# Prefix pairs of a hybrid GLA/short-convolution layer on eight cores: another VectorE order, |z| on ScalarE, gate inputs turned into one bank, decayed keys split whole

## Chip, cores and metric

The kernel runs on all 8 cores of one Trainium2 chip. The time is that of the slowest core, in microseconds (us) of device time; a run of several executions is given by its median. The cores exchange nothing; each computes 512 of the 4096 tokens.

## What is computed

One layer over x (4096 x 1024, float32), cut to what matters here:

```
n = RMSNorm(x) ;  z = n @ W_in            # q, k, v, g_gla, a_low, and four conv parts
log_a = log_sigmoid(a_low @ w_alpha_up + b_alpha) / 16
# per chunk of 64 tokens, 4 heads, dk 64, dv 128:
cum = cumsum(log_a) ;  k_dec = k * exp(cum_end - cum) ;  gamma = exp(cum_end)
state = gamma * state + k_dec^T v ;  o = q @ state(end of the chunk)
y = [RMSNorm(o) * silu(g_gla) ; gated 3-tap convolution]
h = x + y @ W_out ;  h = h + sigmoid(h W_g + b_g) * (p W_ple) ;  out = RMSNorm(h)
```

## The kernel before

Each core needs the state at its first token. It computes it from the 3584 tokens before its own (zeros where there are none), taken backwards in 14 *prefix pairs* of 2 x 128 tokens (`NPRE` = 14, p = 0 to 13). After them come two pairs of own tokens (c = 14 and 15), then the values, states, convolution, output, and gate products. A float32 operand goes through the tensor engine (PE) as a high part (cast to fp32r) and a low part (the rest), in three products (`three`); so each operand needs a cast and a subtraction first.

The steps of a prefix pair p, with the engine and the names:

1. VectorE casts the turned tokens, `xt_high(p)` into XTH, and subtracts, `xt_low(p)` into XTL, each in two halves. PE makes keys and the low-rank gate input, `keys(p, t)`, 128 tokens each, in bank 4 + t.
2. ScalarE (`keys_out`) copies the keys into k_sb and the 16 gate columns three times into a_rep, scaled by rstd, the inverse norm of each token (`x_square`, `x_norm`). The copy into k_sb waits until VectorE has made the decayed keys of the pair before.
3. PE turns a_rep (`turn_a`, L561), ScalarE copies it into aT (`a_high`), VectorE subtracts the low rows (`a_low`).
4. PE makes the logits z (`logits`, L571), 128 x 512 in bank 6.
5. VectorE makes z_min = min(z, 0) and loga = 2 z_min - z = -|z| (`logit_parts`); ScalarE takes Exp and Ln(1 + .) of loga (`log_sigmoid`); VectorE scans z_min - loga into cum (`scans`); ScalarE takes Exp into decT (`decay`); PE turns decT into bank 7 (`turn_decay`, L582).
6. VectorE multiplies keys, rstd and decay into KD (`decayed_keys`), casts it into KDH and subtracts into KDL (`split_keys`), each in two halves of 128 x 256.
7. ScalarE casts the tokens into XH (`x_high`, two halves); VectorE subtracts the first half into XL (`x_low`), GpSimd the second. PE adds the outer product of KD and X to four banks (`outer`), 24 products of 512 columns.

Beside this, pairs 4 to 11 prepare the core's own tokens: VectorE `normalise(p - 4)` (name xo), ScalarE `n_high(p - 5)` (NH), GpSimd `n_low` (NL); pairs 2 to 6 split five weight tiles: ScalarE `w_high` (WH), GpSimd `w_low` (WL). GpSimd makes `own_squares` in pairs 1 to 3.

Every engine runs its list in the written order and waits on semaphores; nothing is planned at run time. PE's list in a pair: `outer(p-1, 0)` first half, `turn_a(p)`, its second half, `logits(p)`, `outer(p-1, 1)`, `keys(p+1, 0)`, `turn_decay(p)`, `keys(p+1, 1)`. ScalarE's: `keys_out(p, 1)`, `a_high`, `n_high`, `w_high`, `x_square(p+1, 0)`, `log_sigmoid(p)`, `x_square(p+1, 1)`, `decay(p)`, `x_norm(p+1)`, `x_high(p+1, 0)`, `keys_out(p+1, 0)`, `x_high(p+1, 1)`. `psum_uses` writes out in which order each of the 8 banks is filled; `fill` waits until the use before has been read (`last_read`).

Of the kernel before, what the change touches and what calls it, by code (L numbers as in the profile page):

```python
# [93 lines left out]
def psum_uses():  # L94

    order = [(f"M{f}{half}", 2 * f + half) for f in range(2) for half in range(2)]
    for c in range(NCHAIN):
        if c == NPRE:
            order += [("q0", 4), ("q1", 5)]
        order += [(f"k{c}{t}", 4 + t) for t in range(2)] + [(f"aT{c}{t}", 4 + t) for t in range(2)]  # L100
        order += [(f"z{c}", 6)]
# [29 lines left out]
def build(nc, xt_pre, x_pre, x_own, p_own, w_ka, w_v, w_tiles, w_up, vectors, eye, out):  # L131
    with ExitStack() as ctx:
# [129 lines left out]
        x_sq, x_ln, x_rstd, m_used, aT_hi = (sem(n) for n in ("x_sq", "x_ln", "x_rstd", "m_used", "aT_hi"))  # L262
        z_cut, z_exp, z_ln = (sem(n) for n in ("z_cut", "z_exp", "z_ln"))
# [1 line left out]
        kdec, kdec_hi, kdec_lo = sem("kdec"), sem("kdec_hi"), sem("kdec_lo")
# [236 lines left out]
        def _(pe):  # L502
# [60 lines left out]
            def logits(c):  # L563
# [4 lines left out]
                for t in range(2):  # L568
                    wait_read(pe, f"aT{c}{t}")
# [538 lines left out]
        def _(dve):  # L1108
# [48 lines left out]
            def logit_parts(c):
# [356 lines left out]
```

## Time and profile before

| | us |
|---|---|
| median of 3 runs | 538.0 |
| lowest and highest | 537.31, 563.13 |
| span of the profiled execution, slowest core (core 0) | 535.3 |
| spans of the 8 cores | 526.2 to 535.3 |
| busy: PE, VectorE, ScalarE, GpSimd (core 0) | 478.4, 294.0, 249.1, 215.9 |

The profiled execution's own time is not among those listed; its span runs from the first to the last instruction of core 0, and lies 2.7 us below the median. Rows of a timeline give start, duration, engine, line, operation, output and inputs, how many instructions are merged into the row, and in brackets the idle time of the engine before it and what ended it. The line can be that of a helper: L1110 and L1113 are VectorE's `tt` and `stt`, L815 is ScalarE's `copy`, L423 is GpSimd's subtraction.

### The profile page before, as it was taken

The page shows a single profiled execution, that of the slowest core. Times are in us where ns is not written, and L with a number is a line of the kernel's source. Part 1 is how long each engine was busy: PE and PEld are TensorE (multiplying, and loading weights), DVE is VectorE, ACT ScalarE, POOL GpSimd, SP SyncE. Part 2 cuts the span into 40 slices and gives each one's busy share as a digit, 9 for nine tenths or more (in the row PEclk, how much of TensorE's full clock was granted, in tenths as well). Part 3 has the DMA queues.
Part 4 walks back from the last instruction along what each step waited for, and adds up shares of the span by engine and source line. Part 5 has one row for each costly group of instructions (what it writes and reads, how often), then busy time and mean ns, then how long its engine had stood idle before and what let it go on. Part 6 is the DMA issues. An engine that isn't in the chain of part 4 may idle for free. (4 is left out here: it accounts for less than half of the span.)

```text
span 535.3 us, 7139 instructions; the slowest of 8 cores (526.2 to 535.3 us)
## 1 busy us (share of the span) xinstructions
PE 478.4 (89%) x2760; PEld 417.0 (78%) x2760; DVE 294.0 (55%) x438; ACT 249.1 (47%) x439; POOL 215.9 (40%) x117
## 2 busy tenths in 40 slices
PE   4687769688899888899999999998999999999992
PEld 4586668577788877788989879897989888888891
DVE  3788998889898887644340520438632111105645
ACT  2573444565665664637411322187731322345463
POOL 2236893253422222325410044138564476635302
PEclk7789977899999998999999999999999999999996
DMA  7994314043444442062000122821232322323004
GB/s 191 328 318 180 150 72 197 12 189 155 158 157 158 158 158 79 2 240 80 1 0 1 40 78 80 279 86 70 85 112 80 100 98 78 119 78 101 18 1 157
DMA packets 15281, 62.12 MB, mean 116 GB/s; under 512 B 1584, under 2 KB 3856, under 8 KB 11664
## 3 DMA queue, kind: packets, MB, share of 16 engines
q1 hardware_dynamic: 15248, 61.67, 32.9%
q8 instruction: 22, 0.36, 0.3%
q14 instruction: 11, 0.09, 0.0%
HBM read 59.57 MB, written 2.10 MB: 115 GB/s over the span
## 5 line engine op out<-in xcount | busy, mean ns | idle before, releaser
L423 POOL TENSOR_TENSOR WL<-w_raw,WH 128x1024 fp32r<-128x1024 f32 x40 | 96.9, 2427 | 113.4 <-ACT WH L815 113.3
L423 POOL TENSOR_TENSOR XL<-x_raw,XH 128x1024 fp32r<-128x1024 f32 x14 | 39.3, 2808 | 104.9 <-ACT XH L815 104.9
L514 PE MATMUL bank<-NH,WH 128*128 128x512 f32 (+2 forms) x240 | 81.1, 338 | 0.6 <-issue 0.6
L516 PE MATMUL bank<-NH,WL 128*128 128x512 f32 (+2 forms) x240 | 80.4, 335 | 0.0
L515 PE MATMUL bank<-NL,WH 128*128 128x512 f32 (+2 forms) x240 | 80.2, 334 | 0.0
L514 PE MATMUL bank<-KAH,XTH 128*128 128x272 f32 x224 | 69.1, 308 | 9.1 <-POOL XTL L423 6.6
L516 PE MATMUL bank<-KAH,XTL 128*128 128x272 f32 x224 | 67.4, 301 | 0.0
L515 PE MATMUL bank<-KAL,XTH 128*128 128x272 f32 x224 | 67.4, 301 | 0.0
L815 ACT ACTIVATE WH<-w_raw 128x1024 fp32r<-128x1024 f32 x40 | 41.9, 1055 | 28.0 <-DMA w_raw<-w_tiles_dram 27.9
L514 PEld LDWEIGHTS bank<-KAH,XTH 128*128 128x128 f32 x224 | 45.4, 203 | 10.0 <-issue 9.4
L514 PEld LDWEIGHTS bank<-NH,WH 128*128 128x128 f32 x240 | 45.2, 188 | 5.9 <-issue 1.1
L516 PEld LDWEIGHTS bank<-NH,WL 128*128 128x128 f32 x240 | 45.3, 189 | 4.9
L515 PEld LDWEIGHTS bank<-NL,WH 128*128 128x128 f32 x240 | 45.4, 189 | 4.8
L514 PE MATMUL bank<-XH,KDH 128*128 128x512 f32 x112 | 47.6, 425 | 0.1
L515 PE MATMUL bank<-XL,KDH 128*128 128x512 f32 x112 | 46.2, 413 | 0.0
L516 PE MATMUL bank<-XH,KDL 128*128 128x512 f32 x112 | 46.0, 411 | 0.0
L515 PEld LDWEIGHTS bank<-KAL,XTH 128*128 128x128 f32 x224 | 45.3, 202 | 0.5
L516 PEld LDWEIGHTS bank<-KAH,XTL 128*128 128x128 f32 x224 | 45.0, 201 | 0.0
L1110 DVE TENSOR_TENSOR XTL<-xt_raw,XTH 128x1024 fp32r<-128x1024 f32 (+1 forms) x27 | 37.3, 1386 | 0.1
L876 ACT ACTIVATE loga<-loga 128x512 f32<-128x512 f32 x16 | 10.1, 633 | 48.8 <-DVE loga L1113 48.8
L828 ACT ACTIVATE squares<-x_raw 128x1024 bf16<-128x1024 f32 x28 | 29.2, 1043 | 2.5 <-issue 1.5
L571 PE MATMUL bank<-aT,wup 96*128 96x256 f32 x32 | 7.9, 330 | 25.2 <-DVE aT L1110 25.1
(176 smaller groups left out, 1073.9 us busy)
## 6 DMA issues: line engine op xcount, KB each, us to landing
w_raw<-w_tiles_dram SPq DMA_DIRECT2D x40, 512.0 KB, 3.5
x_raw<-x_pre_dram SPq DMA_DIRECT2D x13, 1024.0 KB, 4.9
xt_raw<-xt_pre_dram SPq DMA_DIRECT2D x12, 1024.0 KB, 7.3
xo<-x_own_dram SPq DMA_DIRECT2D x1, 2056.0 KB, 19.0
wv_raw<-w_v_dram SPq DMA_DIRECT2D x1, 2048.0 KB, 11.0
res<-x_own_dram SPq DMA_DIRECT2D x1, 2048.0 KB, 11.6
ka_raw<-w_ka_dram SPq DMA_DIRECT2D x4, 272.0 KB, 6.8
ka_raw<-w_ka_dram SPq DMA_DIRECT2D x1, 1088.0 KB, 6.4
```

Of the source, the lines that this page charges most:

```text
L423: pool.tensor_tensor(out_ap, raw_ap, hi_ap.bitcast(F32), ALU.subtract).then_inc(done, 1)
L514: nc.tensor.matmul(out_ap, hi, rhs_hi, start=start, stop=False)
L515: nc.tensor.matmul(out_ap, hi, rhs_lo, start=False, stop=False)
L516: return nc.tensor.matmul(out_ap, lo, rhs_hi, start=False, stop=stop)
L571: mm = nc.tensor.matmul(bank[:, f * PAIR:f * PAIR + PAIR], wup[:, f * P:f * P + P], aT[:], start=True, stop=True)
L815: return nc.scalar.activation(out_ap, in_ap, ACT.Copy, **kw)
L828: nc.scalar.activation(squares[:], x_raw[p % 3][:, t], ACT.Square, accum_out=ssq[:, t:t + 1]).then_inc(x_sq, 1)
L876: nc.scalar.activation(loga[:], loga[:], ACT.Exp).then_inc(z_exp, 1)
L1110: return nc.vector.tensor_tensor(out_ap, a, b, op)
```

## The change

- The gate inputs of both halves are turned into one bank (7, in place of the free columns of 4 and 5), copied by one ScalarE instruction and subtracted by one of VectorE. `turn_a` waits for a new semaphore `a_made`.
- `keys_out` writes a_rep first, and k_sb after it, with the scale rvar = 1/variance instead of rstd, so that `decayed_keys` needs no rstd; `x_norm` has one more Exp for it.
- ScalarE takes |z| out of the bank into loga; VectorE waits for this and then makes z_min; the VectorE instruction for loga is gone, and Exp has scale -1. `scans` now waits for z_min.
- `decayed_keys` and `split_keys` are one instruction of 128 x 512 for each of KD, KDH and KDL; PE waits for the whole.
- VectorE's order in a prefix pair: `x_low(p+1)`, at the end before, stands between `scans` and `decayed_keys`; `xt_low(p+2, 0)`, between them before, stands behind `split_keys`.

```diff
@@ psum_uses
-        order += [(f"k{c}{t}", 4 + t) for t in range(2)] + [(f"aT{c}{t}", 4 + t) for t in range(2)]
+        order += [(f"k{c}{t}", 4 + t) for t in range(2)] + [(f"aT{c}", 7)]
@@ tensor, turn_a
+                name = f"aT{c}"
+                bank = fill(name)
+                pe.wait_ge(a_made, 2 * c + 2)
                 for t in range(2):
-                    name = f"aT{c}{t}"
-                    bank = fill(name)
-                    wait_read(pe, f"k{c}{t}")
-                    done(nc.tensor.transpose(bank[0:UP, KA:KA + P], a_rep[:, t], ident[:]), name)
+                    mm = nc.tensor.transpose(bank[0:UP, t * P:t * P + P], a_rep[:, t], ident[:])
+                done(mm, name)
@@ tensor, outer
-                pe.wait_ge(kdec_lo, 2 * p + t + 1)
+                pe.wait_ge(kdec_lo, p + 1)
@@ scalar, x_norm
-                    wait_decayed_keys(act, p - 2)
-                nc.scalar.activation(rstd[p % 2][:], ssq[:], ACT.Ln, bias=eps[:], scale=1.0 / D_MODEL).then_inc(x_ln, 1)
+                    wait_read(act, f"k{p - 2}1")
+                nc.scalar.activation(rvar[p % 2][:], ssq[:], ACT.Ln, bias=eps[:], scale=1.0 / D_MODEL).then_inc(x_ln, 1)
                 act.wait_ge(x_ln, p + 1)
-                nc.scalar.activation(rstd[p % 2][:], rstd[p % 2][:], ACT.Exp, scale=-0.5).then_inc(x_rstd, 1)
+                nc.scalar.activation(rstd[p % 2][:], rvar[p % 2][:], ACT.Exp, scale=-0.5).then_inc(x_rstd, 1)
+                nc.scalar.activation(rvar[p % 2][:], rvar[p % 2][:], ACT.Exp, scale=-1.0).then_inc(x_rvar, 1)
@@ scalar, keys_out
-                if c > 0:
-                    wait_decayed_keys(act, c - 1)
...
-                copy(k_sb[:, t], bank[:, 0:QK], **by)
...
+                copy(a_rep[:, t].rearrange("p (i r) -> p i r", r=32)[:, :, 0:RANK],
+                     bank[:, QK:KA].unsqueeze(1).broadcast_to([P, 3, RANK]), **once).then_inc(a_made, 1)
+                if c > 0:
+                    wait_decayed_keys(act, c - 1)
+                last_read(copy(k_sb[:, t], bank[:, 0:QK], **twice), name)
@@ scalar, a_high
-                for t in range(2):
-                    bank = wait_filled(act, f"aT{c}{t}")
-                    copy(aT[:, t * P:t * P + P], bank[0:UP, KA:KA + P]).then_inc(aT_hi, 1)
+                bank = wait_filled(act, f"aT{c}")
+                copy(aT[:], bank[0:UP, 0:PAIR]).then_inc(aT_hi, 1)
@@ scalar, log_sigmoid
-                wait_read(act, f"z{c}")
-                nc.scalar.activation(loga[:], loga[:], ACT.Exp).then_inc(z_exp, 1)
+                bank = wait_filled(act, f"z{c}")
...
+                nc.scalar.activation(loga[:], bank[:].rearrange("p (f t) -> p f t", f=2), ACT.Abs).then_inc(z_abs, 1)
+                act.wait_ge(z_abs, c + 1)
+                nc.scalar.activation(loga[:], loga[:], ACT.Exp, scale=-1.0).then_inc(z_exp, 1)
@@ vector, a_low
-                for t in range(2):
...
-                    mm = tt(aT[64:UP, cols], ps[4 + t][64:UP, KA:KA + P], aT[64:UP, cols].bitcast(F32), ALU.subtract)
...
+                mm = tt(aT[64:UP], ps[USES[name][0]][64:UP, 0:PAIR], aT[64:UP].bitcast(F32), ALU.subtract)
@@ vector, logit_parts
-                nc.vector.tensor_scalar(z_min[:], z, 0.0, 1.0, ALU.min, ALU.mult).then_inc(z_cut, 1)
-                dve.wait_ge(z_cut, c + 1)
-                mm = stt(loga[:], z_min[:], 2.0, z, ALU.mult, ALU.subtract)
-                last_read(mm, name)
+                dve.wait_ge(z_abs, c + 1)
+                last_read(nc.vector.tensor_scalar(z_min[:], z, 0.0, 1.0, ALU.min, ALU.mult), name)
@@ vector, decayed_keys, prefix
-                    for t in range(2):
-                        mm = stt(KD[c % 2][:, t], k_sb[:, t], rstd[c % 2][:, t:t + 1], bank[:, t * QK:t * QK + QK],
-                                 ALU.mult, ALU.mult)
+                mm = tt(KD[c % 2][:], k_sb[:], bank[:].rearrange("p (t k) -> p t k", t=2), ALU.mult)
@@ vector, split_keys
-                    nc.vector.tensor_copy(KDH[p % 2][:, t], KD[p % 2][:, t]).then_inc(kdec_hi, 1)
...
-                    tt(KDL[p % 2][:, t], KD[p % 2][:, t], KDH[p % 2][:, t].bitcast(F32), ALU.subtract).then_inc(kdec_lo, 1)
+                wait_decayed_keys(dve, p)
+                nc.vector.tensor_copy(KDH[p % 2][:], KD[p % 2][:]).then_inc(kdec_hi, 1)
+                dve.wait_ge(kdec_hi, p + 1)
+                tt(KDL[p % 2][:], KD[p % 2][:], KDH[p % 2][:].bitcast(F32), ALU.subtract).then_inc(kdec_lo, 1)
@@ vector, the loop over prefix pairs
                 scans(p)
-                if 1 < p < NPRE - 2:
-                    xt_low(p + 2, 0)
+                if 1 < p < NPRE - 1:
+                    x_low(p + 1)
                 decayed_keys(p)
                 split_keys(p)
                 if p < 2:
                     xt_high(p + 2, 0)
                     xt_high(p + 2, 1)
+                if p + 2 < NPRE:
                     xt_low(p + 2, 0)
-                if p + 2 < NPRE:
                     xt_low(p + 2, 1)
                 if p == STAT_PERIOD - 1:
                     split_own_sum()
                 if 0 <= p - NORM_PERIOD < KT:
                     normalise(p - NORM_PERIOD)
-                if 1 < p < NPRE - 1:
-                    x_low(p + 1)
```

## Rows read from the trace of the kernel before

**Rows 1.** Waits of the tensor engine, whole span: us in total, times, longest.
```profile
PE bank L571 <- DVE aT L1110: 25.1, 12, 4.2
PE bank L582 <- ACT decT L893: 7.7, 4, 4.6
```

**Rows 2.** Timeline of VectorE, pairs 7 and 8: start, duration, instruction, idle.
```profile
153.49 0.87 DVE L1113 SCALAR_TENSOR_TENSOR KD<-k_sb,rstd,bank 128x256 f32<-128x256 f32 x2 [0.89 <-PE bank L582]
...
155.35 1.22 DVE L1110 TENSOR_TENSOR XTL<-xt_raw,XTH 128x1024 fp32r<-128x1024 f32 x1
156.49 2.89 DVE L1113 SCALAR_TENSOR_TENSOR xo<-xo,vec,own_r 128x514 f32<-128x514 f32 x1
159.30 1.21 DVE L1110 TENSOR_TENSOR XL<-x_raw,XH 128x1024 fp32r<-128x1024 f32 x1
160.54 0.49 DVE L1110 TENSOR_TENSOR aT<-bank,aT 32x128 fp32r<-32x128 f32 x2
161.69 0.69 DVE L1165 TENSOR_SCALAR z_min<-bank 128x512 f32<-128x512 f32 x1 [0.66 <-PE bank L571]
...
163.03 1.29 DVE L1127 CAST XTH<-xt_raw 128x1024 fp32r<-128x1024 f32 x2
...
164.55 1.39 DVE L1184 TENSOR_TENSOR_SCAN cum<-z_min,cum,loga 128x256 f32<-128x256 f32 x2
...
167.94 0.87 DVE L1113 SCALAR_TENSOR_TENSOR KD<-k_sb,rstd,bank 128x256 f32<-128x256 f32 x2 [0.88 <-PE bank L582]
```

**Rows 3.** Timeline of ScalarE, the same stretch.
```profile
159.41 0.63 ACT L815 ACTIVATE NH<-xo 128x514 fp32r<-128x514 f32 x1 [0.89 <-DVE xo L1113]
...
160.89 0.19 ACT L828 ACTIVATION_READ_ACCUMULATOR squares<-x_raw 128x1 f32 x1
...
166.03 0.63 ACT L893 ACTIVATE decT<-cum 128x512 f32<-128x512 f32 x1 [0.55 <-DVE cum L1184]
...
166.88 0.20 ACT L837 ACTIVATE rstd<-rstd 128x2 f32<-128x2 f32 x1
166.99 1.04 ACT L815 ACTIVATE XH<-x_raw 128x1024 fp32r<-128x1024 f32 x1
```

**Rows 4.** Timeline of GpSimd, pairs 1 to 7.
```profile
54.66 4.29 POOL L423 TENSOR_TENSOR XL<-x_raw,XH 128x1024 fp32r<-128x1024 f32 x1 [5.77 <-ACT XH L815]
...
116.03 2.40 POOL L423 TENSOR_TENSOR WL<-w_raw,WH 128x1024 fp32r<-128x1024 f32 x1 [2.24 <-ACT WH L815]
118.38 1.76 POOL L423 TENSOR_TENSOR NL<-xo,NH 128x514 fp32r<-128x514 f32 x1
...
156.13 2.69 POOL L423 TENSOR_TENSOR XL<-x_raw,XH 128x1024 fp32r<-128x1024 f32 x1 [8.94 <-ACT XH L815]
```

**Rows 5.** Timeline of VectorE, pairs 4 to 6.
```profile
108.45 0.87 DVE L1113 SCALAR_TENSOR_TENSOR KD<-k_sb,rstd,bank 128x256 f32<-128x256 f32 x2 [2.74 <-PE bank L582]
...
117.98 2.71 DVE L1127 CAST XTH<-xt_raw 128x1024 fp32r<-128x1024 f32 x2
...
123.60 0.87 DVE L1113 SCALAR_TENSOR_TENSOR KD<-k_sb,rstd,bank 128x256 f32<-128x256 f32 x2 [0.42 <-PE bank L582]
```

**Rows 6.** Timeline of ScalarE, pair 4.
```profile
107.10 1.04 ACT L815 ACTIVATE XH<-x_raw 128x1024 fp32r<-128x1024 f32 x1
```

**Rows 7.** Tensor engine by window: span, busy, granted clock, DMA share, GB/s.
```profile
80.00:84.00 4.00, 4.00 (x11) 0.50 0.01 4
...
206.00:209.00 3.00, 3.00 (x8) 0.50 0.00 0
```

**Rows 8.** Timeline of the tensor engine, own chunks, first value product.
```profile
261.28 0.48 PE L514 MATMUL bank<-WVH,NH 128*128 128x512 f32 x1
```

**Rows 9.** Timeline of VectorE, own chunks, same moment.
```profile
260.91 3.23 DVE L1113 SCALAR_TENSOR_TENSOR MTL<-bank,vec,MTH 128x256 fp32r<-128x256 f32 x8 [6.63 <-ACT MTH L815]
```

**Rows 10.** Timeline of VectorE, pair 1.
```profile
54.33 2.36 DVE L1110 TENSOR_TENSOR XTL<-xt_raw,XTH 128x1024 fp32r<-128x1024 f32 x2
```

**Rows 11.** Timeline of ScalarE, own chunks, a table load.
```profile
303.35 1.28 ACT L921 ACT_TABLE_LOAD   x1
```

More of the change, by code:

```diff
@@ L219, in build @@
         rstd = [sb(f"rstd{i}", [P, 2]) for i in range(2)]
+        rvar = [sb(f"rvar{i}", [P, 2]) for i in range(2)]
         own_at = region("own_sums_region", 3 * 2080)
@@ L261, in build @@
         x_hi, x_lo, x_lo1 = sem("x_hi"), sem("x_lo"), sem("x_lo1")
[L262 to L263 removed]
+        x_sq, x_ln, x_rstd, x_rvar, m_used = (sem(n) for n in ("x_sq", "x_ln", "x_rstd", "x_rvar", "m_used"))
+        a_made, aT_hi, z_abs, z_exp, z_ln = (sem(n) for n in ("a_made", "aT_hi", "z_abs", "z_exp", "z_ln"))
         scanned, cum_rest, decayed, gamma_made = (sem(n) for n in ("scanned", "cum_rest", "decayed", "gamma_made"))
[L265 removed]
+        kdec_hi, kdec_lo = sem("kdec_hi"), sem("kdec_lo")
         own_step, own_hi, own_lo, own_rstd = sem("own_step"), sem("own_hi"), sem("own_lo"), sem("own_rstd")
@@ L847, in keys_out @@
                 bank = wait_filled(act, name)
-                if c > 0:
-                    wait_decayed_keys(act, c - 1)
                 if is_own(c):
-                    by = {}
+                    once, twice = {}, {}
                 else:
                     act.wait_ge(x_rstd, c + 1)
-                    by = {"scale": rstd[c % 2][:, t:t + 1]}
-                copy(k_sb[:, t], bank[:, 0:QK], **by)
+                    act.wait_ge(x_rvar, c + 1)
+                    once, twice = {"scale": rstd[c % 2][:, t:t + 1]}, {"scale": rvar[c % 2][:, t:t + 1]}
                 if c == 0 and t == 0:
@@ L859, in keys_out @@
                 if c > 0:
-                    wait_filled(act, f"aT{c - 1}{t}")
-                mm = copy(a_rep[:, t].rearrange("p (i r) -> p i r", r=32)[:, :, 0:RANK],
-                          bank[:, QK:KA].unsqueeze(1).broadcast_to([P, 3, RANK]), **by)
-                last_read(mm, name)
+                    wait_filled(act, f"aT{c - 1}")
+                copy(a_rep[:, t].rearrange("p (i r) -> p i r", r=32)[:, :, 0:RANK],
[3 more added lines that the diff above has]
+                last_read(copy(k_sb[:, t], bank[:, 0:QK], **twice), name)
             def a_high(c):
@@ L1149, in a_low @@
             def a_low(c):
-                for t in range(2):
-                    dve.wait_ge(aT_hi, 2 * c + t + 1)
-                    cols = slice(t * P, t * P + P)
-                    name = f"aT{c}{t}"
-                    mm = tt(aT[64:UP, cols], ps[4 + t][64:UP, KA:KA + P], aT[64:UP, cols].bitcast(F32), ALU.subtract)
-                    last_read(mm, name)
+                dve.wait_ge(aT_hi, c + 1)
+                name = f"aT{c}"
+                mm = tt(aT[64:UP], ps[USES[name][0]][64:UP, 0:PAIR], aT[64:UP].bitcast(F32), ALU.subtract)
+                last_read(mm, name)
             def logit_parts(c):
@@ L1214, in decayed_keys @@
                     wait_outer(dve, NPRE - 1)
-                    mm = tt(KD[c % 2][:], k_sb[:], bank[:].rearrange("p (t k) -> p t k", t=2), ALU.mult)
-                else:
-                    for t in range(2):
-                        mm = stt(KD[c % 2][:, t], k_sb[:, t], rstd[c % 2][:, t:t + 1], bank[:, t * QK:t * QK + QK],
-                                 ALU.mult, ALU.mult)
-                        if t == 0:
-                            mm.then_inc(kdec, 1)
+                mm = tt(KD[c % 2][:], k_sb[:], bank[:].rearrange("p (t k) -> p t k", t=2), ALU.mult)
                 last_read(mm, name)
             def split_keys(p):
-                dve.wait_ge(kdec, p + 1)
-                for t in range(2):
-                    if t == 1:
-                        wait_decayed_keys(dve, p)
-                    nc.vector.tensor_copy(KDH[p % 2][:, t], KD[p % 2][:, t]).then_inc(kdec_hi, 1)
-                for t in range(2):
-                    dve.wait_ge(kdec_hi, 2 * p + t + 1)
-                    tt(KDL[p % 2][:, t], KD[p % 2][:, t], KDH[p % 2][:, t].bitcast(F32), ALU.subtract).then_inc(kdec_lo, 1)
+                wait_decayed_keys(dve, p)
+                nc.vector.tensor_copy(KDH[p % 2][:], KD[p % 2][:]).then_inc(kdec_hi, 1)
+                dve.wait_ge(kdec_hi, p + 1)
+                tt(KDL[p % 2][:], KD[p % 2][:], KDH[p % 2][:].bitcast(F32), ALU.subtract).then_inc(kdec_lo, 1)
             def normalise(k):
```

7 lines of the change are left out of this document (5 added, 2 removed).

## The prediction

> **What bounds the kernel now.** I read the waits of the tensor engine first. They name two places, both in the prefix pairs: the logits wait 25.1 us, in 12 stretches, for VectorE's `a_low`, and the turn of the decay waits 7.7 us for ScalarE [rows 1]. Then I followed VectorE's and ScalarE's timelines through one undisturbed pair, p = 8 [rows 2, 3]. KD starts at 153.49 in pair 7 and at 167.94 in pair 8: 14.45 us, an interval that pairs 7 to 10 all have. It is a closed loop, and I cut it in two at L = 161.03, where `a_low` ends (160.54 + 0.49) and the logits start.
>
> Front, L to KD: z_min starts at 161.69, the scans start at 164.55 and end at 165.93 (call this S = L + 4.9), and KD starts at L + 6.9 after 0.88 us of idle time that the turned bank ended [rows 2]. So the front is paced by PE's own list (outer products, keys, then the turn), and VectorE has 0.88 us to spare there.
>
> Back, KD to L: 7.54 us. KD, KDH and KDL take until 155.35, the XTL half ends at 156.57, and then `normalise` lasts 2.89 us [rows 2]. That isn't its work: GpSimd's XL runs from 156.13 to 158.82 [rows 4], and `normalise` ends 0.56 us after it. Two-input VectorE work and GpSimd's subtraction exclude each other here. XL (1.21) and aT (0.49) follow.
> The Trainium skill says the same (SBUF — State Buffer, Who interferes with whom): the shared port pair is an exclusive lock, and an instruction with two SBUF inputs contends for it; the trace agrees, with the 2.89 us.
>
> Whatever shortens neither L to KD nor KD to L is worth nothing in these pairs.
>
> **The change, part by part** (pairs 7 to 10, T = start of KD).
>
> *Whole KD, KDH, KDL.* 1.86 us now, for six instructions. Three of 128 x 512: z_min, of the same size out of a bank, took 0.69 [rows 2]; KDL I take at 0.69 too, KDH at 0.4, as two casts of 1024 columns took 1.29. Sum about 1.8 with the waits: a gain of 0.1 (bounds 0 and 0.2).
>
> *a_low and aT merged.* One instruction of twice the columns in place of two; 0.49 becomes about 0.42. Gain 0.1 on the loop. The a_rep order and ScalarE's aT gain nothing: `a_low` stands behind VectorE's own queue, not behind ScalarE.
>
> *The new end of the list.* Behind KDL (T + 1.8) now stand `xt_low` half 0 (to T + 2.9), `xt_low` half 1, `normalise`, `a_low`. GpSimd asks for the lock near T + 2.2, since the keys' copy that precedes `x_high(p+1, 1)` still waits for KD; it gets it at 2.9 and holds it about 2.3, to 5.2. Then 1.1 for XTL, 0.6 for `normalise`, 0.45 for `a_low`: L at T + 7.4. XL is gone from here, XTL has come: the same 1.2 us of work. Back: 7.4 in place of 7.54.
>
> *|z| on ScalarE.* VectorE loses one pass of about 0.7, but must wait for |z|, which ScalarE makes in about 0.63 (as decT, the same columns [rows 3]). That is even, if ScalarE is there in time. It isn't. Before `log_sigmoid` it has `n_high`, which waits for `normalise`: NH starts at 159.41, three hundredths behind the end of `normalise`, and `x_square` follows to 161.08 [rows 3], so 1.7 us after `normalise`. Before, XL and the two aT passes lay between `normalise` and L, 1.65 us. Now only `a_low` does, 0.5, and the logits are read 0.6 after L: ScalarE is 0.6 us late. |z| at L + 1.2 to 1.85, z_min to L + 2.6, casts to L + 3.8, scans (1.45 with the copy) to S = L + 5.3, in place of 4.9. Alone this would hide in the 0.88 us.
>
> *x_low(p+1) ahead of decayed_keys.* This is the large term. `x_low(p+1)` needs XH(p+1, 0), which ScalarE makes only after decT and `x_norm`. XH ran from 166.99 to 168.03, so it ended at S + 2.1, when KD had already started [rows 2, 3]. With one more small Exp (0.1 to 0.2, by the 0.20 of the rstd row) it ends at S + 2.2; XL takes 1.2 more, and KD can start at S + 3.5 = L + 8.8, against L + 6.9. The floor, with ScalarE in time, is L + 8.2. Behind the waiting XL are queued KD, the split, both XTL, `normalise` and `a_low`; k_sb on ScalarE waits for KD, and with it XH(p+1, 1) and GpSimd's XL; PE waits for KDL (L + 10.6, where its keys end at L + 9.9) and then for aT.
>
> Interval: 8.8 + 7.4 = 16.2, so 1.75 more per pair, four times: **7.0 us** (bounds 4.4, with ScalarE in time, and 9).
>
> *Pairs 5 and 6* have `w_high` between `n_high` and `x_square` too, 1 us more before |z|: L + 2.2 to 2.85, z_min to L + 3.6. There GpSimd's WL and NL run one after the other, 116.03 to 118.43 and 118.38 to 120.14, and held up the casts, 2.71 in place of 1.29 [rows 4, 5]. Both come 1 us later against L, with `n_high`, and NL gets the lock before the casts; the casts end near L + 6.1, S = L + 7.6, KD at L + 11.0. It was at 123.60 [rows 5], L + 7.55 in pair 5 and 7.85 in pair 6. Less the back half's 0.15: +3.3 and +3.0, **6.2 us** (bounds 3 and 8).
>
> *Pair 4:* XH(5, 0) ended at 108.14, 0.3 before KD at 108.45 [rows 5, 6]. XL after it puts KD at 109.4: **+0.8 us**. *Pairs 0 to 3* are a mixture: `x_low(3)` and `x_low(4)` delay KD, fewer passes meet GpSimd's `own_squares`. I take **0** (bounds -3 and +4). *Pair 11* had PE at 1.2 GHz (granted clock 0.50 [rows 7]) behind its logits, so its KD came late anyway: **+0.3**. Pairs 12 and 13 are bound by PE: 0.
>
> *One bank for the gate inputs.* In the loop bank 7 has been read long before. But bank 7 is also that of `v0`. For c = 14, PE turns a and goes on with the first value product at 261.28 [rows 8]; now this product must wait until `a_low(14)` has read bank 7. VectorE reaches `a_low` only behind the eight MTL passes, which end at 264.14 [rows 9]; with 0.45 for it PE starts at 264.6. PE has no slack from here to the output stage: **+3.3 us**. Such a gap is also followed by a stretch at 1.2 GHz: at 80 to 84 the granted clock was 0.50, after a wait of the logits [rows 7]. Here nothing hides it; I take **+1.5** (bounds 0 and 3).
>
> Sum: 7.0 + 6.2 + 0.8 + 0 + 0.3 + 3.3 + 1.5 = 19.1 us. The profiled span of 535.3 becomes about 554.4, and with the 2.7 us between span and median the time is **557 us**.
>
> **Rivals.**
>
> *A, not slower: GpSimd loses the lock.* In pair 1 GpSimd asked for XL at 54.66, 0.33 into the first of two XTL passes; both passed unhindered (2.36 for two [rows 10]), and its own row lasted 4.29 in place of 2.69 [rows 4]. If in the new order `xt_low` half 1 and `normalise` both pass ahead of GpSimd, the back half is 1.8 + 1.1 + 1.1 + 0.6 + 0.45 = 5.05 in place of 7.4. That is 2.3 less in each of pairs 4 to 11, 18.4 us in all: 538.6, no change. It decides as soon as both pass. Against: in pairs 5 to 11 GpSimd, asking in the middle of XTL, got the lock before `normalise` each time; and if only half 1 passes, GpSimd takes its 2.3 us ahead of `normalise`, and L is where it was. The Trainium skill (same section) lets the order of issue decide who blocks, which would give A its time if both passes count as issued first.
>
> *B, the wait for XH hides more than I think.* VectorE's idle time ahead of KD was 0.88, and the late ScalarE may cost nothing in pairs 5 and 6, as the casts stood behind GpSimd before as well. With the lower bounds, 4.4 + 3 + 0.8 - 3 + 0 + 3.3 + 0: 8.5 us, 546.5.
>
> *C, the clock.* More idle time of PE in each pair (3.1 in place of 1.7 us in pairs 7 to 10) may bring more stretches at 1.2 GHz. The outer products behind the logits then take 2.4 us longer; KD from PE's side comes at L + 9.2 instead of L + 8.8, so most hides; with the upper bounds of the other terms 567.
>
> *D, Abs isn't in the table that ScalarE has loaded.* A load takes 1.28 us [rows 11], two for each of 14 pairs in the front half: 36 us, 593. Before, Square, Copy, Exp and Ln needed no load here, so one set holds much. The Trainium skill (ScalarE: Activation LUTs, Table sets) names abs among the cheap functions that every set has, which speaks against D.
>
> **How the numbers follow.** Forecast 0.68, B 0.12, A 0.12, C 0.06, D 0.02. The forecast's own range is 549 to 564. To leave out no more than 0.2, the range takes in B and C but not A and D: 545 to 567. A measurement of this kernel can tell about 2%, 10.8 us, from no change, so slower means above 548.8. Slower: forecast 0.66 of 0.68, a third of B, C and D, 0.78. Faster below 527.2 needs A and the lower bounds of everything else: 0.05. The rest, 0.17, is the same.
>
> **What the profile would show.** Right: VectorE's wait ahead of XL, ended by ScalarE's XH, in pairs 3 to 12, and KD no longer waiting for the bank; interval of KD about 16.2 in pairs 7 to 10; z_min waiting for loga, 1.2 us after the bank; the logits' wait still ended by aT, 2.4 each; a PE wait of 3.3 ahead of `v0`, ended by aT. Wrong if: XTL and `normalise` both run before GpSimd's XL (A); table loads next to loga (D); or KD starts at L + 7, which would refute the large term.

## Result

The changed kernel takes 562.7 us (median of 4 runs, 561.7 to 565.35), the kernel before 538.0. The ratio is 1.047, 95% interval 1.044 to 1.050: slower, by 24.8 us. The forecast was 557 us, 545 to 567. The profiled execution took 563.1 us, with a span of 561.3 us on its slowest core (core 4), against 535.3; its cores span 555.4 to 561.3 us. The forecast counted against 535.3, so 26.0 us are to be explained. In the session of four experiments (XL and XTL both behind the split, both ahead of it, and the two kernels with old order and v0 in bank 4) some cores of many executions, of the kernel before too, had a lower granted clock (near 0.91) and the kernel before took 546.2 us, so of those four the ratios and the intervals count, and for three of them also the median span of the cores with a clock of 0.94 or more (the *full-clock span*), which is 534.0 us for the kernel before.

The waits of the tensor engine after the change (total, times, longest), which answer to [rows 1]:

```profile
PE bank L571 <- DVE aT L1115: 27.8, 13, 4.5
PE bank L582 <- ACT decT L898: 11.6, 5, 6.1
...
PE bank L515 <- DVE aT L1115: 3.1, 1, 3.1
PE bank L515 <- DVE KDL L1115: 2.9, 4, 0.8
```

The logits' wait grew by 2.7 us only, the turn's by 3.9, and two waits shown here are new: 3.1 us ahead of the first value product, and 2.9 us for KDL. These sum to 12.6, half of the loss; the waits not shown, at the start and behind the pairs, changed singly by up to 3.9 us but cancel to 0.4. The rest of the loss is in the length of PE's work (busy 491.6 us in place of 478.4): some of these waits are followed by stretches at 1.2 GHz, below.

The timeline of VectorE in the changed kernel, pairs 7 and 8 on core 4, which answers to [rows 2] (start, duration, instruction, and in brackets the idle time before it and what ended it):

```profile
165.58 0.68 DVE L1115 TENSOR_TENSOR KD<-k_sb,bank 128x512 f32<-128x512 f32 x1
...
167.36 4.55 DVE L1115 TENSOR_TENSOR XTL<-xt_raw,XTH 128x1024 fp32r<-128x1024 f32 x2
171.83 0.74 DVE L1118 SCALAR_TENSOR_TENSOR xo<-xo,vec,own_r 128x514 f32<-128x514 f32 x1
172.60 0.42 DVE L1115 TENSOR_TENSOR aT<-bank,aT 32x256 fp32r<-32x256 f32 x1
174.90 0.69 DVE L1169 TENSOR_SCALAR z_min<-bank 128x512 f32<-128x512 f32 x1 [1.87 <-ACT loga L879]
...
176.90 1.39 DVE L1186 TENSOR_TENSOR_SCAN cum<-z_min,cum,loga 128x256 f32<-128x256 f32 x2
180.51 1.22 DVE L1115 TENSOR_TENSOR XL<-x_raw,XH 128x1024 fp32r<-128x1024 f32 x1 [2.22 <-ACT XH L815]
181.66 0.68 DVE L1115 TENSOR_TENSOR KD<-k_sb,bank 128x512 f32<-128x512 f32 x1
```

KD starts at 165.58 and 181.66: 16.08 us apart, 14.45 before. Cut at L = 173.02, where `a_low` ends, the back half is 7.44 us (7.54 before) and the front 8.64 (6.91 before). The whole difference is in the front: VectorE waits 2.22 us for XH with nothing to do, then runs XL, and KD follows at once. The timeline of ScalarE in the same interval, which answers to [rows 3]:

```profile
172.61 0.63 ACT L815 ACTIVATE NH<-xo 128x514 fp32r<-128x514 f32 x1 [2.74 <-DVE xo L1118]
...
174.09 0.19 ACT L828 ACTIVATION_READ_ACCUMULATOR squares<-x_raw 128x1 f32 x1
174.19 0.57 ACT L879 ACTIVATE loga<-bank 128x512 f32<-128x512 f32 x1
...
178.39 0.63 ACT L898 ACTIVATE decT<-cum 128x512 f32<-128x512 f32 x1 [1.26 <-DVE cum L1186]
...
179.34 0.19 ACT L838 ACTIVATE rvar<-rvar 128x2 f32<-128x2 f32 x1
179.44 1.04 ACT L815 ACTIVATE XH<-x_raw 128x1024 fp32r<-128x1024 f32 x1
```

NH again starts just as `normalise` ends, |z| starts at L + 1.17, behind the squares, and XH ends at 180.48, 2.19 us after the scans (176.90 + 1.39). The third small Exp (179.34) costs 0.1 us.

GpSimd's timeline, which answers to [rows 4], is next. It asks 0.43 us into the first XTL, gets the lock between the two, and holds it until 170.83; the two take 4.55 us:

```profile
167.79 3.04 POOL L424 TENSOR_TENSOR XL<-x_raw,XH 128x1024 fp32r<-128x1024 f32 x1 [9.25 <-ACT XH L815]
```

The timeline of VectorE in pairs 4 to 6 answers to [rows 5]. KD starts 18.13 us apart both times, against 15.15 and 15.43; the two casts of pair 5 take 2.39 us, of which GpSimd's NL holds up the second.

```profile
113.23 0.68 DVE L1115 TENSOR_TENSOR KD<-k_sb,bank 128x512 f32<-128x512 f32 x1
...
124.23 2.39 DVE L1132 CAST XTH<-xt_raw 128x1024 fp32r<-128x1024 f32 x2
...
131.36 0.68 DVE L1115 TENSOR_TENSOR KD<-k_sb,bank 128x512 f32<-128x512 f32 x1
...
149.49 0.68 DVE L1115 TENSOR_TENSOR KD<-k_sb,bank 128x512 f32<-128x512 f32 x1
```

The timeline of the tensor engine at the first own value product answers to [rows 8]:

```profile
283.11 0.80 PE L515 MATMUL bank<-WVH,NH 128*128 128x512 f32 x1 [3.12 <-DVE aT L1115]
```

Its timeline at the logits of pair 8, before and after (core 0, then core 4):

```profile
161.18 0.48 PE L571 MATMUL bank<-aT,wup 96*128 96x256 f32 x2 [1.71 <-DVE aT L1110]
```

```profile
173.17 0.63 PE L571 MATMUL bank<-aT,wup 96*128 96x256 f32 x2 [2.38 <-DVE aT L1115]
```

Its granted clock in four windows (columns: span, busy time and instructions, clock, DMA share, GB/s), which answers to [rows 7]:

```profile
157.00:160.00 3.00, 2.90 (x14) 1.00 0.00 0
...
170.00:173.00 3.00, 0.79 (x4) 1.00 0.00 0
173.00:176.00 3.00, 2.83 (x8) 0.55 0.03 5
...
283.00:286.00 3.00, 2.89 (x7) 0.51 0.00 0
```

The value product waits 3.12 us for aT and then runs at 1.2 GHz. It happens in the pairs too, but not in each: in pair 8 the logits wait 2.38 us and the clock is then 0.55 for three microseconds; in pair 7 they wait 2.43 us, until 157.10, and the clock stays at 1.00. In pairs 9 and 10 the wait is 1.8 us, with a fall in pair 9 alone. The interval of KD is 16.1 us in all four, whatever the clock. Before the change the wait was 1.7 us, and on core 0 PE held 2.4 GHz through pairs 7 to 10.

### The profile page after: what moved, and what is told of

Same layout as the page of the kernel before. It is cut to its first block, busy times and chain, and to the rows that moved or that the text cites. A ratio compares the mean times of both kernels' runs of the same rounds, so it can differ in the third digit from the quotient of the medians.

```text
span 561.3 us, 7119 instructions; the slowest of 8 cores (555.4 to 561.3 us)
## 1 busy us (share of the span) xinstructions
PE 491.6 (88%) x2760; PEld 427.0 (76%) x2760; DVE 283.7 (51%) x364; ACT 258.3 (46%) x453; POOL 216.4 (39%) x117
## 4 chain that ended last, share of the span: by engine, by line
PE 46%; DVE 30%; ACT 10%; issue 6%; DMA 5%; SPq 2%; DVEq 0%; ACTq 0%
PE bank L515 15%; PE bank L517 14%; PE bank L516 14%; DVE XTL L1115 10%; DVE XTH L1132 4%; DVE cum L1186 3%; DMA w_raw<-w_tiles_dram 3%; DVE sig L1115 2%; DMA xt_raw<-xt_pre_dram 2%; ACT XH L815 2%; DVE res L1115 2%; DVE KD L1115 1%; ACT squares L828 1%; ACT WH L815 1%; DVE z_min L1169 1%
## 5 line engine op out<-in xcount | busy, mean ns | idle before, releaser
L424 POOL TENSOR_TENSOR XL<-x_raw,XH 128x1024 fp32r<-128x1024 f32 x14 | 41.4, 2958 | 111.8 <-ACT XH L815 111.8
L1115 DVE TENSOR_TENSOR XTL<-xt_raw,XTH 128x1024 fp32r<-128x1024 f32 (+1 forms) x27 | 59.1, 2226 | 0.1
L515 PE MATMUL bank<-XH,KDH 128*128 128x512 f32 x112 | 50.1, 447 | 2.9 <-DVE KDL L1115 2.9
L516 PE MATMUL bank<-XL,KDH 128*128 128x512 f32 x112 | 48.6, 434 | 0.0
L517 PE MATMUL bank<-XH,KDL 128*128 128x512 f32 x112 | 48.2, 430 | 0.0
L1115 DVE TENSOR_TENSOR XL<-x_raw,XH 128x1024 fp32r<-128x1024 f32 x14 | 18.8, 1341 | 26.5 <-ACT XH L815 26.4
```

The lines of the kernel that those rows point to most:

```text
L424: pool.tensor_tensor(out_ap, raw_ap, hi_ap.bitcast(F32), ALU.subtract).then_inc(done, 1)
L515: nc.tensor.matmul(out_ap, hi, rhs_hi, start=start, stop=False)
L516: nc.tensor.matmul(out_ap, hi, rhs_lo, start=False, stop=False)
L517: return nc.tensor.matmul(out_ap, lo, rhs_hi, start=False, stop=stop)
L1115: return nc.vector.tensor_tensor(out_ap, a, b, op)
```

## Where the 26 us of the two profiled executions are

From the starts of KD on the two cores, before and after, in us:

| stretch | before | after | difference | forecast |
|---|---|---|---|---|
| start to KD 0 | 32.8 | 33.7 | +0.9 | 0 |
| KD 0 to KD 3 | 56.6 | 59.1 | +2.4 | 0 (-3 to +4) |
| KD 3 to KD 4 | 19.0 | 20.4 | +1.4 | +0.8 |
| KD 4 to KD 6 | 30.6 | 36.3 | +5.7 | +6.2 |
| KD 6 to KD 10 | 57.8 | 64.4 | +6.5 | +7.0 |
| KD 10 to KD 11 | 16.0 | 16.1 | +0.1 | +0.3 |
| KD 11 to KD 13 | 29.5 | 31.0 | +1.4 | 0 |
| KD 13 to the first MTL | 18.5 | 18.5 | 0 | 0 |
| MTL to s_init | 35.6 | 40.2 | +4.7 | +4.8 |
| s_init to the end | 238.9 | 241.7 | +2.8 | 0 |

Two single cores are compared here. On average over all eight cores of the same two executions most stretches differ by what the table says within 0.5 us, but KD 0 to KD 3 grew by 4.2 us, KD 10 to KD 13 by 2.3, and s_init to the end by 1.3.

## Experiments

Ratios are to the kernel before on the same chip, in the same session. "Interval" is that of KD in pairs 7 to 10.

| kernel | us | ratio (95% interval) | interval |
|---|---|---|---|
| as changed | 562.7 | 1.047 (1.044 to 1.050) | 16.1 |
| old VectorE order | 540.9 | 1.004 (1.000 to 1.008) | 14.3 |
| z_min and loga on VectorE | 560.8 | 1.042 (1.037 to 1.047) | 15.7 to 16.0 |
| v0 in bank 4 | 557.1 | 1.036 (1.032 to 1.039) | 16.1 |
| before, with the new order alone | 550.3 | 1.023 (1.020 to 1.026) | 15.7 and 16.0 in turn |
| before, with the z part alone | 537.0 | 0.994 (0.991 to 0.998) | 14.5 |
| squares behind log_sigmoid | 559.3 | 1.038 (1.033 to 1.043) | 15.6 to 15.9 |
| XL and XTL both behind the split | 564.4 | 1.038 (1.023 to 1.054) | 17.1 |
| XTL and XL both ahead of KD | 547.5 | 1.007 (1.002 to 1.012) | 14.9 |
| old order, v0 in bank 4 | 538.5 | 0.988 (0.983 to 0.993) | 14.3 |
| old order, v0 in bank 4, z on VectorE | 539.4 | 0.988 (0.971 to 1.005) | 14.3 |
| mixed order | 522.0 | 0.967 (0.961 to 0.972) | 12.6 |
| mixed order with the z part | 517.5 | 0.960 (0.957 to 0.964) | 12.5 |

**Old VectorE order in the changed kernel.**

```diff
                 scans(p)
-                if 1 < p < NPRE - 1:
-                    x_low(p + 1)
+                if 1 < p < NPRE - 2:
+                    xt_low(p + 2, 0)
                 decayed_keys(p)
...
                     normalise(p - NORM_PERIOD)
+                if 1 < p < NPRE - 1:
+                    x_low(p + 1)
```

> The changed kernel with the old VectorE order of a prefix pair (XL(p+1) at the end, XTL half 0 between scans and decayed keys); all else as changed. My theory (XL waiting for XH ahead of the decayed keys is the large term): the interval of KD in pairs 7 to 10 falls from 16.1 to 14.3 to 14.5 us, that of pairs 5 and 6 from 18.1 to about 15.3, pair 2 from 23.0 to 18 to 19; the time from 562.7 to 543 to 548 us, that is the kernel before plus the 5 us of the shared bank. Rival 1 (|z| on ScalarE, late behind NH and the squares, is the cost): the interval stays above 15.5 and the time above 555. Rival 2 (the two XTL passes behind the split, held up by GpSimd, are the cost): as my theory in time, but then VectorE's wait ahead of KD is not ended by PE.

21.8 us of the 24.8 go with the order; 540.9 is even below the 543 to 548 that were expected. On core 0 the interval is 14.31. In the timeline of its VectorE the idle time ahead of KD, 1.01 us, is ended by PE's turned bank again:

```profile
162.49 0.69 DVE L1115 TENSOR_TENSOR KD<-k_sb,bank 128x512 f32<-128x512 f32 x1 [1.01 <-PE bank L582]
...
176.80 0.69 DVE L1115 TENSOR_TENSOR KD<-k_sb,bank 128x512 f32<-128x512 f32 x1 [1.01 <-PE bank L582]
```

Pair 2 missed too. KD 1 to KD 2 is 21.6 us, not 18 to 19. In pair 1 GpSimd now gets the lock between the two XTL (4.54 us, against 2.36 in [rows 10]), and the scans later stand behind its WL. The kernel with the merged instructions and nothing else of order and z has the same 4.55 and 21.7. So this cost, 3.5 us in one place, goes with the merged instructions and not with the order.

**The order alone in the kernel before.** The same lines, the other way.

> The kernel before with the new VectorE order alone (XL(p+1) ahead of the decayed keys, XTL half 0 behind the split). My theory: scans end at L + 4.9, XH ends 2.1 later, KD starts at L + 8.3; interval 15.8 in pairs 7 to 10, 17 in pairs 5 and 6, pair 2 up by 3 to 5; the time is 550 to 556 us. Rival (the wait hides in VectorE's 0.88 us of idle time; the order costs only together with |z| on ScalarE): 538 to 543.

The timeline of VectorE in this kernel:

```profile
173.04 1.23 DVE L1110 TENSOR_TENSOR XL<-x_raw,XH 128x1024 fp32r<-128x1024 f32 x1 [2.13 <-ACT XH L815]
174.18 0.87 DVE L1113 SCALAR_TENSOR_TENSOR KD<-k_sb,rstd,bank 128x256 f32<-128x256 f32 x2
...
176.04 2.35 DVE L1110 TENSOR_TENSOR XTL<-xt_raw,XTH 128x1024 fp32r<-128x1024 f32 x2
178.31 2.86 DVE L1113 SCALAR_TENSOR_TENSOR xo<-xo,vec,own_r 128x514 f32<-128x514 f32 x1
181.20 0.49 DVE L1110 TENSOR_TENSOR aT<-bank,aT 32x128 fp32r<-32x128 f32 x2
```

11.6 us by itself; in the changed kernel it costs 21.8. Pairs 5 and 6 take 18.0 and 18.2 us, not 17, although VectorE makes loga here: |z| isn't what makes them long. The wait for XH is there in full (2.13 us). The two XTL passes run without a break here (2.35), though GpSimd asked at 176.82, in the first one; then `normalise` stands behind GpSimd, 2.86 us, and the back half is 7.51. That is the half of rival A that I had called worthless, and it is: L doesn't move.

**z_min and loga back on VectorE, in the changed kernel.**

```diff
@@ vector, logit_parts
-                dve.wait_ge(z_abs, c + 1)
-                last_read(nc.vector.tensor_scalar(z_min[:], z, 0.0, 1.0, ALU.min, ALU.mult), name)
+                nc.vector.tensor_scalar(z_min[:], z, 0.0, 1.0, ALU.min, ALU.mult).then_inc(z_abs, 1)
+                dve.wait_ge(z_abs, c + 1)
+                mm = stt(loga[:], z_min[:], 2.0, z, ALU.mult, ALU.subtract)
+                last_read(mm, name)
```

> The changed kernel with z_min and loga both made by VectorE again, ScalarE only Exp and Ln; order and all else as changed. My theory: scans end 0.4 us sooner after the logits in pairs 7 to 10 (interval 15.7 in place of 16.1), 1 us sooner in pairs 5 and 6; the time falls by 4 to 6 us to 557 to 559. Rival 1 (|z| is the main cost): it falls by more than 12 us. If |z| on ScalarE costs nothing: 562 to 564.

1.9 us faster than the changed kernel, less than the 4 to 6 expected, and the two intervals of the ratios overlap. The rival, over 12 us, is out. Pairs 7 to 10 gain up to 0.4 us as expected, but pairs 5 and 6, where 1 us was expected, gain nothing (18.1). The timeline of VectorE in pair 5 shows why:

```profile
124.61 3.90 DVE L1127 CAST XTH<-xt_raw 128x1024 fp32r<-128x1024 f32 x2
```

With z_min sooner the casts start sooner against L (1.99 us behind it, 3.54 in the changed kernel), meet GpSimd's WL (123.85 to 126.24) as well as its NL, and end 5.9 us behind L all the same, as in the changed kernel. So GpSimd's two passes set the end of the casts there, and their time against L goes with `n_high` and so with the order.

**The z part alone in the kernel before.** The same lines, the other way.

> The kernel before with |z| made by ScalarE and z_min behind it by VectorE, nothing else. My theory: in the old order ScalarE is ready at about 0.1 us after the logits in pairs 7 to 10, and what it is late hides in VectorE's 0.88 us ahead of KD, so these intervals stay at 14.4 to 14.5 us; in pairs 5 and 6 it is 0.6 us late. 537 to 541, same as before. Rival (|z| on ScalarE costs by itself, 0.4 us or more a pair): 543 or more.

It costs nothing, and may gain a little (0.994, below 1 by its interval). In the timeline of VectorE z_min waits 1.39 us for |z|, and KD still waits 1.00 us for the bank:

```profile
189.07 0.69 DVE L1171 TENSOR_SCALAR z_min<-bank 128x512 f32<-128x512 f32 x1 [1.39 <-ACT loga L879]
...
194.59 0.87 DVE L1118 SCALAR_TENSOR_TENSOR KD<-k_sb,rstd,bank 128x256 f32<-128x256 f32 x2 [1.00 <-PE bank L582]
```

**ScalarE's squares behind log_sigmoid, in the changed kernel.**

```diff
-                if 0 < p < NPRE - 1:
-                    x_square(p + 1, 0)
                 log_sigmoid(p)
+                if 0 < p < NPRE - 1:
+                    x_square(p + 1, 0)
```

> The changed kernel with ScalarE's log_sigmoid(p) ahead of the first x_square(p+1) in place of behind it. My theory: |z| starts when the logits are there, 0.6 us sooner in pairs 7 to 10, but z_min, casts and scans gain at most 0.5 each: interval 15.6 to 15.7 in place of 16.1; pairs 5 and 6 gain less, since GpSimd's WL then meets the casts; 558 to 561 against 562.7. If lateness is not what holds z_min: 562 to 564. If the squares then delay decT: 563 to 566.

559.3 us, 3.4 less, as expected; pairs 5 and 6 stay at 18.1. So |z| being late costs some 3 us, and only because something else has eaten VectorE's slack.

**v0 in another bank.**

```diff
-            order += [("v0", 7)]
+            order += [("v0", 4)]
```

> The changed kernel with the first value product v0 in bank 4 in place of bank 7, nothing else. My theory: the wait of 3.1 to 3.4 us ahead of the first value product goes, and the stretch at 1.2 GHz behind it, 5 us in all: 557 to 559. If PE has slack after it: no change, 562 to 564.

5.6 us less, for one digit. From the first MTL to s_init it is 35.55 us again on all eight cores, as before the change. In the timeline of the tensor engine the product follows the turn with no idle time ahead of it:

```profile
278.70 0.48 PE L515 MATMUL bank<-WVH,NH 128*128 128x512 f32 x1
```

**Which of the two moves costs?**

```diff
@@ both behind the split: XL at the end, XTL half 0 behind the split
-                if 1 < p < NPRE - 1:
-                    x_low(p + 1)
                 decayed_keys(p)
...
+                if 1 < p < NPRE - 1:
+                    x_low(p + 1)
@@ both ahead of the decayed keys
                 scans(p)
+                if 1 < p < NPRE - 2:
+                    xt_low(p + 2, 0)
                 if 1 < p < NPRE - 1:
                     x_low(p + 1)
```

> The changed kernel with XL(p+1) back at the end of the list and XTL half 0 left behind the split: nothing but the scans stands ahead of the decayed keys. My theory: the front is PE's, 6.9 us; behind KD stand both XTL, normalise, XL and aT, with GpSimd's 2.3 us in the middle, 8.5 us; interval 15.2 to 15.5 in pairs 7 to 10, KD waiting for the turned bank; 550 to 556. If the wait for XH is the whole cost of the order: as the old order, 541.

> The changed kernel with XTL half 0 back between scans and decayed keys and XL(p+1) left there, behind it. My theory: XTL hides in the wait for XH, so the front stays at 8.6 us, and the back loses one pass of 1.1 us behind GpSimd's lock; interval 14.9 to 15.2 in pairs 7 to 10; 546 to 553. If each of the two moves costs only through GpSimd's lock: as the old order, 541.

Both ahead came out as worked out: front 8.64, back 6.26, interval 14.89 on core 0, by the timeline of its VectorE. (Its full-clock span is 542.8 us, 8.8 more than that of the kernel before, where the ratio of 1.007 makes it 3.8.)

```profile
151.18 1.20 DVE L1115 TENSOR_TENSOR XTL<-xt_raw,XTH 128x1024 fp32r<-128x1024 f32 x1
153.49 1.23 DVE L1115 TENSOR_TENSOR XL<-x_raw,XH 128x1024 fp32r<-128x1024 f32 x1 [1.11 <-ACT XH L815]
154.63 0.68 DVE L1115 TENSOR_TENSOR KD<-k_sb,bank 128x512 f32<-128x512 f32 x1
...
169.53 0.68 DVE L1115 TENSOR_TENSOR KD<-k_sb,bank 128x512 f32<-128x512 f32 x1
```

XTL hides in the wait for XH, and 1.1 us of VectorE work is gone from the back half. Both behind did not: the interval is 17.1, not 15.2 to 15.5, and the time 564.4, not 550 to 556. The timeline of VectorE on core 4 shows where KD waits:

```profile
170.64 0.42 DVE L1115 TENSOR_TENSOR aT<-bank,aT 32x256 fp32r<-32x256 f32 x1
...
179.53 0.69 DVE L1115 TENSOR_TENSOR KD<-k_sb,bank 128x512 f32<-128x512 f32 x1 [3.51 <-PE bank L582]
```

The timeline of the tensor engine in the same kernel shows the wait ahead of the logits, and its window the clock there:

```profile
171.21 0.65 PE L571 MATMUL bank<-aT,wup 96*128 96x256 f32 x2 [2.78 <-DVE aT L1115]
```

```profile
171.00:174.00 3.00, 2.79 (x8) 0.56 0.03 5
```

No XL stands ahead of KD, but KD waits 3.51 us for the turned bank: L to KD is 8.47 us. The longer back half (8.60) makes PE wait longer ahead of the logits (2.78 us), and then PE works at 1.2 GHz (0.56), in each of pairs 5 to 12 on this core, so its own front grows from 6.9 to 8.5. The front has two floors: the wait for XH (8.64) and PE behind a long wait (8.47). In the changed kernel the second hides under the first, and taking the first alone away gives nothing back: KD 0 to KD 13 takes 227.4 us here on average over the cores, 226.8 in the changed kernel.

Taken one at a time, from the old order with its interval of 14.3, XL ahead of KD adds 0.6 us a pair (14.9, and 547.5 us against 540.9), XTL behind the split 2.7 (17.1), and both together 1.8 (16.1): once XTL stands behind the split, XL ahead of KD is a gain of 1.0 there, which pairs 5 and 6 (18.1 against 17.1) in part give back.

Why the order costs 21.8 us with the rest of the change and 11.6 without it is another matter, and not one of pairs 5 and 6. On core 0 of each kernel the order adds 6.0 us to pairs 5 and 6 in the changed kernel and 5.6 in the kernel before, and 7.1 and 6.8 to pairs 7 to 10. The difference is in pairs 2 to 4 (KD 1 to KD 4): 7.9 us more in the changed kernel, 2.9 us less in the kernel before. The back halves behind KD 2 and KD 3 are 4.9 and 7.8 us with the order alone, 6.8 and 10.0 in the changed kernel; behind KD 2 GpSimd comes between the two XTL passes in the changed kernel and behind both with the order alone. What the rest of it is was not separated.

**The merged instructions.** Two kernels: the changed one with the edits of "old VectorE order" and "v0 in another bank" together, and the same with "z_min and loga back on VectorE" as well, so that of the change only the merged instructions and the new banks are left.

> The changed kernel with the old VectorE order and v0 in bank 4, so that |z| on ScalarE and the merged instructions remain. My theory: the two costs add up, 540.9 less 5.6 is 535 to 536. If the stall of the shared bank only hides another: 539 to 541.

> As the kernel before in this list, but with z_min and loga on VectorE too: of the change only the whole KD, KDH and KDL, the one turned bank with its one copy and subtraction, a_rep ahead of k_sb, and rvar remain. My theory: 0.15 to 0.25 us a pair less in the back half, 2 to 4 us in all: 534 to 537. If the merged instructions gain nothing: 538 to 539.

Both ratios are 0.988, but the interval of the second reaches 1.005. The full-clock spans give less: 529.7 and 530.6 us, 4.3 and 3.4 below the 534.0 of the kernel before. Taken off 538.0 that is 533.7 and 534.6, close to the first expectation (535 to 536) and in the second (534 to 537). So the two are 0.6% to 1.2% faster, which the recorded interval shows for the first alone. The interval of KD on core 0 is 14.31 in both, 0.15 below before: the merges give that much per pair, and |z| on ScalarE nothing.

**A faster order.** The third order puts each pass where VectorE would stand idle: XL(p) behind `a_low(p)`, while PE makes the logits; `normalise` and XTL half 0 between scans and decayed keys, while ScalarE and PE turn the decay; and only one XTL pass between the split and `a_low`.

```diff
                 a_low(p)
+                if p > 1:
+                    x_low(p)
                 logit_parts(p)
...
                 scans(p)
-                if 1 < p < NPRE - 1:
-                    x_low(p + 1)
+                if p > NORM_PERIOD and p - NORM_PERIOD < KT:
+                    normalise(p - NORM_PERIOD)
+                if 1 < p < NPRE - 2:
+                    xt_low(p + 2, 0)
                 decayed_keys(p)
                 split_keys(p)
...
                 if p + 2 < NPRE:
                     xt_low(p + 2, 1)
```

The calls at the old places go; pairs 0 and 1 and `normalise(0)` keep theirs. Both kernels have v0 in bank 4. The first has z_min and loga back on VectorE, by the edit above. The second has |z| on ScalarE, and `log_sigmoid` ahead of the squares as well.

> An attempt at a faster kernel from the parts: the changed kernel with z_min and loga on VectorE, v0 in bank 4, and a third VectorE order: XL(p) right behind a_low(p), normalise and XTL half 0 between scans and decayed keys, only XTL half 1 between the split and a_low. My theory (the loop is front L to KD plus back KD to L): the back half falls from 7.4 to about 5.5 us, where aT itself is late, the front is 7.1 to 7.3; interval 12.6 to 13.0 in pairs 5 to 11, against 14.45; 518 to 525. Rival (the gain is lost to GpSimd's lock on casts or scans, or to the clock): 530 to 538.

> As the mixed kernel before it in this list, but |z| on ScalarE, with log_sigmoid ahead of the first x_square. My theory: VectorE has one pass less, but XL(p) behind a_low hides behind |z|, so the front is 0.4 us shorter than there or the same, as PE's own list then sets it: 516 to 525. If ScalarE becomes the later one (decT behind two squares): 2 to 5 us more than the mixed kernel.

First the timeline of VectorE in the second of the two:

```profile
154.63 0.69 DVE L1115 TENSOR_TENSOR KD<-k_sb,bank 128x512 f32<-128x512 f32 x1 [0.28 <-PE bank L582]
...
156.42 1.22 DVE L1115 TENSOR_TENSOR XTL<-xt_raw,XTH 128x1024 fp32r<-128x1024 f32 x1
159.72 0.42 DVE L1115 TENSOR_TENSOR aT<-bank,aT 32x256 fp32r<-32x256 f32 x1 [2.08 <-ACT aT L815]
160.18 1.23 DVE L1115 TENSOR_TENSOR XL<-x_raw,XH 128x1024 fp32r<-128x1024 f32 x1
...
165.01 0.72 DVE L1118 SCALAR_TENSOR_TENSOR xo<-xo,vec,own_r 128x514 f32<-128x514 f32 x1
...
167.15 0.69 DVE L1115 TENSOR_TENSOR KD<-k_sb,bank 128x512 f32<-128x512 f32 x1 [0.28 <-PE bank L582]
```

Then a window of its tensor engine:

```profile
150.00:162.50 12.50, 12.50 (x81) 1.00 0.52 168
```

The interval is 12.5 us in pairs 7 to 12, and PE is busy all of it at 2.4 GHz; pairs 5 and 6 stay longer (14.6 and 14.2). `a_low` now waits for ScalarE's aT (2.08 us idle), not in VectorE's queue, and `normalise` takes 0.72 us in place of 2.89, as GpSimd isn't at work there. Against the kernel before this is 4.0% less, and 4.5 us less than the same order with z on VectorE (522.0): in this order |z| on ScalarE, with `log_sigmoid` ahead of the squares, is a gain, 2.4 us of it in pair 2 (KD 1 to KD 2 is 18.0 in place of 20.4); the two were not separated.

## Why the prediction held, and where it missed

- **Bound, a loop of front and back half:** right. The forecast interval was 8.8 + 7.4, the measured one 8.64 + 7.44; with both passes ahead only the back half shrank, to 6.26, as worked out beforehand.
- **XL ahead of the decayed keys as the large term:** the wait was right, but the cost is not XL's alone. The wait for XH ended by ScalarE is there in pairs 2 to 12 (26.4 us in 11 waits), and XH ends 2.19 us after the scans, forecast 2.2. The old order (21.8 us) and the order alone (11.6) take back or make both moves together, so they show the 1.75 of the pair of moves and not that of XL: against the old order's 14.31, XL ahead alone adds 0.6 us to the interval (1.7 to the front, and 1.1 off the back). The forecast's sum, front plus back, had both moves in it and so came out. The wait for XH is not the only floor of the front, as rival C had in part: the clock's price was to be mostly hidden, and is, until XL goes.
- **|z| on ScalarE is late:** z_min at L + 1.88, forecast 1.9. Its price by experiment is 2 to 3 us, all outside pairs 5 and 6; alone it costs nothing.
- **Pairs 5 and 6:** 5.7 against 6.2 (6.3 by the forecast's own figures, 3.3 + 3.0). Half of the mechanism held: WL and NL come 1.2 us later against L, and the casts end at L + 5.9, forecast 6.1. The late |z|, told as part of it, has no share: with the old z in the changed kernel they stay at 18.1, and with the order alone in the kernel before they are 18.0 and 18.2.
- **The shared bank:** 4.7 us against 4.8 on the profiled cores, 5.6 by the run that removes it.
- **The step that failed** is the sum's term for the pairs that I did not work through. "Pairs 12 and 13 are bound by PE: 0" was wrong for pair 12. PE does bind it, but at the low clock, behind a logits' wait of 1.97 us: its front grew from 6.9 to 8.45 us, +1.4, and KD 12 stands 0.45 us behind XL waiting for the turned bank. In the kernel before, that stretch at 1.2 GHz fell in pair 11 on core 0 and in pair 12 on core 4; over all cores the two pairs grew by 2.3 us, forecast 0.3. "Pairs 0 to 3: 0" measured +2.4 on the profiled cores, inside its bounds, but +4.2 on average over eight, just outside them, so that the bounds held there is partly luck. KD 1 to KD 2 alone grew by 4.9 us; 3.5 of it is what goes with the lost lock in pair 1, which I gave to no term. Pair 4 measured 1.4, not 0.8. The row of KD 12, from the timeline of VectorE in the changed kernel:

```profile
245.84 0.69 DVE L1115 TENSOR_TENSOR KD<-k_sb,bank 128x512 f32<-128x512 f32 x1 [0.45 <-PE bank L582]
```

- **The tail, forecast 0, measured +2.8 on the profiled cores:** more than half of this is the choice of cores. Behind s_init PE has one wait in the convolution stage, 0.6 us on core 0 before and 2.1 on core 4 after, which the profile puts down to nothing; but in the kernel before, too, it is 2.15 us on cores 4, 5 and 7, and the kernel with the z part alone has it and is no slower. Over all eight cores s_init to the end grew by 1.3 us on average, from 239.1 to 240.4. The cause of that stays open.
- **Rivals:** A did not occur: GpSimd came between the two XTL passes in each of pairs 0 to 11. D did not: no table load stands next to loga. B's 546.5 was too low, C's 567 (566.4 by its own terms) too high; its PE side at L + 9.2 was L + 8.47 where it could be seen. Of the signs listed, the logits' wait of 2.4 us in each pair was 1.8 in pairs 9 and 10.

The profiled difference, 26.0 us against 19.1, is 6.9 more than forecast; the range of 545 to 567 holds the 562.7, and the forecast of 557 is 5.7 below it. Pairs 0 to 4 and 12 make up 4.4 of it, the start and the tail 3.7; the worked terms were 1.3 too large together.

## What to carry over

Before moving a pass into an engine's idle time, look up when its input is made, and write down the sum of idle time, wait and pass: here a pass of 1.2 us, moved to where the engine had 0.9 us of idle time, brought a wait of 2.2 us with it, on the engine that everyone else waits for. A bank's next user inherits the wait of the one before, so a tile moved to another bank must be checked against every later name in that bank's order, not only in the loop. And when one floor is removed and nothing moves, look for the second at the same height, and at the clock behind a longer wait first.

## What the runs showed of the chip

- With both passes behind the split the tensor engine waited 2.78 us ahead of the logits in each of pairs 5 to 12 on core 4, and behind each wait a stretch at a granted clock of 0.50 followed, which set the front half at 8.47 us. In the changed kernel, with waits of 1.8 to 2.4 us in these eight pairs, it followed in six, and not in pairs 7 (2.43) and 10 (1.80); in the kernel before, with waits of 1.7, in one. So the length of the wait alone does not tell, and an engine that waits can be slower for its next 3 us as well.
- Who gets the lock between two VectorE passes and a waiting GpSimd is not told by when GpSimd asks: asking 0.33 us into the first pass it came behind both [rows 4, 10], at 0.43 us between them (after), and at 0.78 us behind both again (the order alone). It goes with the kernel. Over all cores, counting each time that GpSimd asked during the first of two XTL passes: in the eleven kernels with the merged instructions it came between them, 573 times of 573. In the three without (before, the z part alone, the order alone) it came behind both in 24 of 24 in pair 1 and, with the order alone, in 80 of 80 from pair 2 on; only in pair 0 both occur, 15 behind and 9 between. Which part of the merged instructions does this was not tested. The Trainium skill (SBUF — State Buffer, Who interferes with whom) says that the order of issue decides who blocks; the 4.55 us agrees with that if each pass issues by itself, the 2.36 and 2.35 us only if two passes count as issued together.
- An activation that reads |z| out of a bank took 0.57 to 0.60 us for 128 x 512, and its |z| needed no table load beside Exp and Ln.
